# GpSimd's order in the expert blocks: gather first, then the wait for the add behind, then the pair list

## The edit

In the loop, the gather of block b + 3 is now the first thing of a turn. Then GpSimd waits for the add of the turn behind (`stored_below`), frees `yS`, loads the pair list of block b, adds the block's outputs when they are ready, and asks for the next list of row numbers. The wait at the end of the turn is gone. The first turn and the gather of block 3 are pulled out ahead of the loop, so the loop has 28 turns for 32 blocks, where it had 29. The bytes moved and the number of transfers stay the same.

```diff
-            def stored(b):
-                pool.wait_ge(y_st, b * 16 + 16)
+            def stored_below(b):
+                pool.wait_ge(y_st, b * 16)
                 pool.sem_inc(y_free, 1)
...
-            with pool.Fori(0, third_last) as b:
+            gather(pool, 3)
+            pairs_of(0)
+            scatter(0)
+            rows_of(pool, 4)
+            with pool.Fori(1, third_last) as b:
+                gather(pool, b + 3)
+                stored_below(b)
                 pairs_of(b)
-                gather(pool, b + 3)
                 scatter(b)
                 rows_of(pool, b + 4)
-                stored(b)
             for b in (third_last, second_last, last):
+                stored_below(b)
                 pairs_of(b)
                 scatter(b)
-                stored(b)
+            stored_below(nb)
```

## The program it belongs to

```python
# h2 = RMSNorm(x); every token goes to 2 of 32 experts; pairs are sorted by expert, packed into blocks
xb = x_pad[buf_tok].reshape(n_blocks, MOE_BLOCK, D)          # gather of rows
def run_block(args):
    xb_i, e = args
    hid = jax.nn.silu(xb_i @ w_gate[e]) * (xb_i @ w_up[e])
    return hid @ w_down[e]
yb = lax.map(run_block, (xb, blk_e))
y = zeros.at[buf_tok].add(yb.reshape(P, D) * buf_w[:, None])  # scatter-add of rows
x = x + y[:T]
```

## Where the time went without the edit

| what | value |
|---|---|
| median of 3 runs | 1564.08 us |
| profiled execution | 1566.09 us, span 1564.4 us |
| TensorE busy from 1020 to 1500 us | 462.6 of 480 us, at full granted clock |
| TensorE's waits there | 10.2 us for gathered rows, 7.0 us for VectorE's split of them |
| DMA engines there | 16 engines busy all the time, 375 GB/s |
| ScalarE's wait there for the pair list | 54.5 us in 25 times, longest 3.9 us |
| pair-list load to pair-list load | 18.8 us, mean of 17 turns from 1178.09 to 1497.02 us |
| issue of the gather by GpSimd | 0.96 to 5.5 us, median 2.0 us |
| add near the end, little other traffic | starts 1518.98 us, next pair list 1525.77 us |

### Its profile

One profiled execution on the slowest core, in us unless ns is written; L12 is line 12 of the kernel. 1 busy time (PEld: TensorE's weight loads), 2 busy tenths in 40 slices (PEclk: granted clock), 3 DMA queues, 4 the chain that ended last, 5 costly groups with the idle time before them and its releaser, 6 DMA issues. The chain is left out here.

```text
span 1564.4 us, 24029 instructions
## 1 busy us (share of the span) xinstructions
PE 1428.9 (91%) x7847; PEld 1232.9 (79%) x7847; DVE 1077.7 (69%) x1678; ACT 861.4 (55%) x1197; POOL 385.9 (25%) x487
## 2 busy tenths in 40 slices
PE   5999999999999999999999459899999999999980
PEld 5899999989899998989999337667666766766660
DVE  5686445468565546865554658888889888888853
ACT  4645433465453336645332426677777777777742
POOL 1123122012221511122122222333233233313123
PEclk9999999999999999999999769999999999999995
DMA  6225433243543324432436269999999999999967
GB/s 235 87 98 193 138 122 121 95 151 110 179 125 122 122 83 150 137 132 81 155 122 243 86 219 376 354 379 378 369 374 372 377 379 380 380 372 383 367 193 252
DMA packets 72320, 351.61 MB, mean 225 GB/s; under 512 B 10753, under 2 KB 11410, under 8 KB 47506
## 3 DMA queue, kind: packets, MB, share of 16 engines
q1 hardware_dynamic: 58050, 310.38, 54.0%
q0 software_dynamic: 9824, 25.28, 7.0%
q10 hardware_dynamic: 4368, 14.94, 2.4%
HBM read 322.75 MB, written 28.65 MB: 225 GB/s over the span
## 5 line engine op out<-in xcount | busy, mean ns | idle before, releaser
L447 DVE TENSOR_TENSOR wlo<-est,whi 128x2048 fp32r<-128x2048 f32 x193 | 438.6, 2288 | 76.6 <-ACT whi L443 75.9
L443 ACT ACTIVATE whi<-est 128x2048 fp32r<-128x2048 f32 x193 | 366.3, 1914 | 105.0 <-PE ps L1806 72.8
L940 DVE TENSOR_TENSOR w<-stage,w 128x1024 fp32r<-128x1024 f32 x171 | 219.2, 1308 | 47.9 <-ACT w L651 45.8
L651 ACT ACTIVATE w<-stage 128x1024 fp32r<-128x1024 f32 x171 | 175.2, 1056 | 91.6 <-PE ps L1380 78.0
L1804 PE MATMUL ps<-whi,xT 128*96 128x512 f32 x512 | 205.5, 401 | 12.1 <-DVE xT L1751 11.8
L1806 PE MATMUL ps<-whi,xT 128*96 128x512 f32 x512 | 203.9, 398 | 0.0
L1805 PE MATMUL ps<-wlo,xT 128*96 128x512 f32 x512 | 202.8, 396 | 0.0
L1378 PE MATMUL ps<-w,hT 128*128 128x384 f32 x576 | 199.3, 346 | 2.5 <-DVE w L940 2.5
L1380 PE MATMUL ps<-w,hT 128*128 128x384 f32 x576 | 193.0, 335 | 0.0
L1379 PE MATMUL ps<-w,hT 128*128 128x384 f32 x576 | 192.7, 335 | 0.0
L1378 PE MATMUL ps<-hT,w 128*128 128x384 f32 x408 | 138.3, 339 | 3.6 <-DVE w L940 3.6
(11 more groups left out here) (237 smaller groups left out, 2684.3 us busy)
## 6 DMA issues: line engine op xcount, KB each, us to landing
est<-wexp SPq DMA_DIRECT2D x193, 1024.0 KB, 10.8
stage<-wmix SPq DMA_DIRECT2D x171, 512.0 KB, 3.7
H<-x_all SPq DMA_DIRECT2D x9, 512.0 KB, 8.0
XR<-x_all SPq DMA_DIRECT2D x9, 512.0 KB, 5.4
x_scratch<-XR ACTq DMA_DIRECT2D x9, 512.0 KB, 2.6
h_scratch<-H ACTq DMA_DIRECT2D x9, 512.0 KB, 2.9
cx<-x_scratch SPq DMA_DIRECT2D x9, 512.0 KB, 7.8
y_all<-co ACTq DMA_DIRECT2D x9, 512.0 KB, 6.9
```

What stands on the lines that cost most here:

```text
L443: act.activation(whi[q][:], est[q][:], ACT.Copy).then_inc(e_hi[q], 1)
L447: vec.tensor_tensor(wlo[q][:], est[q][:], whi[q][:].bitcast(F32), ALU.subtract).then_inc(e_lo[q], 1)
L651: act.activation(whl[w % 2][0][:, q * PIECE:(q + 1) * PIECE], stage[r % STAGE][:], ACT.Copy)\
L940: vec.tensor_tensor(whl[w % 2][1][o], stage[r % STAGE][:], whl[w % 2][0][o].bitcast(F32), ALU.subtract).then_inc(w_lo, 1)
```

## Measured

Change in run time: +2.9%.

The changed kernel takes 1611.97 us, the median of 4 runs (1602.04 to 1618.94), beside 1566.22 us for the kernel before in the same comparison: a ratio of 1.0291, 95% interval 1.0237 to 1.0346. It is 45.7 us slower. The profiled execution has a span of 1606.9 us.

A forecast was written before the change was run, and what follows sets the result against it. TensorE was taken to bound the expert stage; GpSimd's chain of 11.7 + 1.5 + 11.8 + 0.4 = 25.4 us, or 20 us lightly loaded, was taken as 22 us: 3.2 us more in 28 turns, 90 us, giving 1655 us (1585 to 1720).

The forecast's parts named there:

- the pair list lands only with the gather: GpSimd's queue: the pair list, now behind the gather, should land some 11.7 us after the gather starts.
- the row list lands with the add: GpSimd's queue: the next row list, right behind the add, lands about 11.8 us after the add starts.
- gather's start to list: First term of the GpSimd turn: 11.7 us, from 1.9 us of issue and 9.8 us of gather.
- add's start to row list: Third term of the GpSimd turn: 11.8 us from the add's start until the next row list lands.
- The two small terms: In the GpSimd turn: 1.5 us for the outputs' add after the pair list, and 0.4 us after the row list.
- a longer turn takes load off the engines: DMA engines: less loaded in a longer turn; an add took 6.8 us with little load, making the turn 20 us.
- The lower bound of 20 us: GpSimd's turn with little DMA load and an add of 6.8 us, in place of 25.4 us.
- The turn before: GpSimd's turn in the kernel before the change, taken as 18.8 us.
- Dropping the wait for the add wins 1 to 2 us: GpSimd: removing the wait for the add ahead of the gather wins 1 to 2 us.
- The win named for the other side, up to 17 us of TensorE's waits: If the list does not queue behind the gather, most of TensorE's 17 us of waits go: 1551 us; faster: chance 0.13.
- The 18.3 us that the forecast gave TensorE for a block: Expert stage: TensorE's time, under which GpSimd's turn stays if the small list does not queue behind the gather.

## Looking back

### Why the prediction was right in its direction and twice too large in its size

**The main cause.** The change put GpSimd's four transfers into one closed chain on one software queue: the pair list behind the gather, the outputs behind the list, the add behind the outputs, the row list behind the add, and the next gather behind the row list. One lap takes 20.0 us in the mean, longer than the 18.5 us of a block before, and its steps fill it: 10.5 us from the gather's start until the list has landed, 1.8 us to the add, 6.7 us until the row list has landed, 0.9 us to the next gather. Two cuts at different places show it. With the row list asked for ahead of the add, and nothing else different from the changed kernel, the time is 1566.24 us beside 1566.14 us of the kernel before. With the pair list loaded by ScalarE as soon as the add behind is reported, it is 1572.66 us, a ratio of 1.0042. And with the gather and the pair list exchanged in the kernel before, with its wait at the end of the turn kept, it is 1622.18 us: the order costs by itself, also where the wait is not moved.

**The forecast's step that the pair list lands only with the gather: right.** Ahead of the gather the list took 4.9 us; behind it, 8.5 us. In one turn the gather was done at 1378.5 us, the list at 1379.2 us, and ScalarE began the outputs at 1379.31 us. The Trainium skill says in "DMA: Bandwidth & Descriptors", section "Two DMAs through the same engine are not ordered", that within one queue of one DMA engine descriptors start in order. The two landings, 0.7 us apart here and 0.1 to 0.8 us in 25 turns, fit that; the starts themselves are not in the trace.

**The step that the row list lands with the add: right, but smaller.** An add was done at 1368.65 us, and the list issued 1.1 us behind it was there at 1368.78 us.

**The size: two terms of the sum were too large.** The forecast took 25.4 us for a lap in full traffic and 20 us in little, chose 22 us, and came to 90 us; 45.7 us were measured. The term "gather's start to list" was set at 11.7 us, by adding 1.9 us of issue to a landing time of 9.8 us that is counted from the start of the issue; it measured 10.5 us in the mean. The term "add's start to row list" was set at 11.8 us, from a turn before whose rows give 11.2 us (add at 1223.60 us, list landed 7.9 us after its issue at 1226.91 us); it measured 6.7 us, as the add itself fell from 9.7 to 6.8 us. The two small terms were 1.5 and 0.4 us and measured 1.8 and 0.9 us.

The forecast had said that a longer turn takes load off the engines, and the traffic did fall, from 375 to 354 GB/s, with a weight piece landing in 7.7 us where it took 11.4. That this made the add shorter is likely and not shown. Before, the add began while a gather on its queue was still under way (add at 1184.72 us, gather landed at 1189.2 us); in the changed kernel the gather had landed (1378.5 us, add at 1381.01 us). With the row list ahead of the add the gather had landed too (1313.8 us, add at 1316.17 us), and the add took 9.1 us at 374 GB/s, which speaks for the traffic; but there a row list stood ahead of the add.

The lower bound of 20 us was nearly the measured lap, in part by luck: its 11.7 us was 1.2 us too long, and its two small terms 0.8 us too short. The turn before was also taken a little long, at 18.8 us from 17 turns; it is 18.54 us over 25. The loss is the small difference of two near numbers, 20.0 and 18.5 us, so 2 us too much in the lap doubled it.

**"Dropping the wait for the add wins 1 to 2 us": not shown.** With the wait kept and only the order changed the kernel took 1622.18 us (ratio 1.0313 to 1.039), with it dropped 1611.97 us (1.0237 to 1.0346). The intervals overlap; the medians differ by 10 us, some 0.4 us a turn. There is little to win there, as the row list that the gather now waits for lands with the add that it no longer waits for (1368.78 and 1368.65 us).

**The win named for the other side, up to 17 us of TensorE's waits, did not come.** TensorE's wait for gathered rows did go, from 10.2 us to none. But TensorE's wait for split rows rose from 7.0 to 27.0 us. The likely reason is that ScalarE and VectorE stood at the pair list (ScalarE 131.3 us in place of 54.5) and came late to the splits: in one turn VectorE took up the outputs at 1360.15 us, when the list was there, had 1.6 us of idle time in the 12.4 us until it began the split of the rows at 1372.54 us, and TensorE waited 1.14 us for that split. It is not the whole reason: with the pair list loaded by ScalarE as soon as the add behind was reported, ScalarE stood only 42.4 us at the list and TensorE still waited 22.1 us for split rows. Standing there is not harmful by itself: with the row list ahead of the add ScalarE still stood 107.2 us at the list in 25 turns and the time was that of before. Even there, with every gather issued as soon as TensorE had freed its buffer and no wait for rows left, nothing was won: TensorE waited 21.7 us for VectorE's split. The 18.3 us that the forecast gave TensorE for a block stands in no row; 462.6 us busy in 480 at 18.54 us a turn are 17.9 us.

### What to carry to other kernels

When transfers that depend on each other share one queue, draw the lap: which transfer waits, by a semaphore or by its place in the queue, for which other, until you are back at the start. A small list behind a large gather landed with the gather here, and an exchange that shortens one wait can close a lap that used to be two laps side by side; compare that lap with the time of a block, with landing times counted from where the profile counts them. To mend it, cut the lap at a transfer that needs nothing of what it stands behind: here one line moved gave back all 46 us.

### What the runs showed of the hardware that was not expected

- A queue of its own did not give the small list its 4.9 us back: on ScalarE's queue it took 6.9 and 6.2 us. The Trainium skill says in "DMA: Bandwidth & Descriptors", section "Issuing engines are not separate DMA queues", that transfers of all engines run on the same 16 DMA engines and interleave; these numbers fit that, as the list left the queue of the gather and still shared the engines with gather and weights, but no run shows that this sharing is the reason.
- The same add of 96 rows takes 9.7 us in the kernel before and 6.8 us in the slower one, where the DMA engines moved 354 GB/s instead of 375 and the gather ahead of the add had landed.
- TensorE's granted clock was lower in the changed kernel. The windows of the changed kernel (us, busy time and count of each engine, granted clock, DMA share, GB/s) show 1.00, the level of 2.4 GHz, where it was busy 37.68 of 40 us, and 0.93, in part the level of 1.2 GHz, in the next 40 us with 34.64 us busy:

```profile
1340.00:1380.00 40.00, 37.68 (x177) 26.55 (x176) 33.11 (x23) 27.13 (x24) 7.18 (x8) 1.00 1.02 373
1380.00:1420.00 40.00, 34.64 (x154) 24.05 (x153) 31.75 (x22) 25.63 (x21) 11.12 (x8) 0.93 0.97 343
```

  Over the stage its mean was 0.96 to 0.97, against 0.99 to 1.00 before. The first of each three products of gate and up took 415 ns in the mean in place of 401 ns. How much of the 46 us passed through this was not measured by itself; with the row list ahead of the add, where TensorE was busy 458.3 of 480 us, the mean was back at 1.00.
